# Values of two dilated units on the two column halves of the array, with probabilities scaled before they are turned

## The chip, the cores and the metric

The program runs on all 8 NeuronCores of one Trainium2 chip. Each core has a tensor engine (PE, whose loads of stationary operands are recorded apart as PEld), a vector engine (DVE), a scalar engine (ACT), GpSimd (POOL) and a queue engine (SP). The metric is the device time of one execution in microseconds, that of the slowest core; smaller is better.

## What is computed

One layer of a decoder trunk: a mixer of two attention branches and a gated feed-forward network, for a prompt of 1024 positions and for 8 sequences of 8 new tokens with a cache of 4096. The change lies in the second branch of the prompt, three groups of four 64-wide heads with dilated windows:

```python
DIL_PATTERNS = ((128, 1), (512, 4), (2048, 16))
B_HEADS, HEAD_DIM = 4, 64
# per group g and head: keys at distance dil*j, j = 0..128
sc = einsum('bdnqhe,bdnkhe->bdnhqk', qs, kb) * ATTN_SCALE
sc = where(mask, sc, -inf)
m = max(sc, -1); p = exp(sc - m); den = sum(p, -1)
o = einsum('bdnhqk,bdnkhe->bdnqhe', p / den, vb)
lse = m + log(den)
# the groups are then weighted by their softmax denominators
w = softmax(stack(lses), 0)
y = sum(w[..., None] * o, 0)            # 4 heads x 64 columns
x = x + rmsnorm((sigmoid(ga) * oa + sigmoid(gb) * (y @ w_b_up)) @ w_out, post_g)
```

Weighting the groups by their denominators is one softmax over the keys of all three groups, and so the kernel computes it: one row of scores of all groups for each head.

## The kernel before

Every core owns 128 query positions and 8 new tokens (OWN = 136 columns) and computes the keys and values that they need. `prompt` covers projection and attention, `merge_and_ffn` the rest. Each of the seven "sections" of 256 columns (three of the dilated branch, four of the differential one) is projected as keys (`k`, L985) and values (`v`, L1005), with weights and inputs split into a high and a low part, so each product is three matmuls; queries are plain f32 products (`q`, L975).

Attention goes by "units". Units 0 to 3 are the four dilated heads (BH = 4), units 4 to 11 the eight differential ones. A dilated unit has nine blocks of 128 keys (B_BLOCKS). Its steps are:

- `pair` (L1030 to L1052): scores of units n and n+1 on PE, eight blocks each into the four banks `p_scores`, the ninth of both into a `p_z` bank. ACT copies the ninth blocks into two slots of `oA` (L1326); DVE adds the mask, takes the maxima and writes `prob` (L1538, L1543) and makes the bias of the exponential (L1553).
- `exp` (L1316, ACT): exponentials of `prob` and of the ninth block in place, with row sums.
- `combine` (L1577, L1581, DVE): the sum of the two row sums and its reciprocal REC; semaphore `s_a` tells PE.
- `turn_a` (L1058, PE): the nine blocks of probabilities are transposed into a `p_t` bank, at most four at a time; ACT copies each into `aT` (L1307).
- `values` (L1067, PE): nine matmuls, the turned block (128 keys x 128 queries) stationary, 128 columns of values moving. These are two heads wide, so half of the output is not used.
- `scale` (L1600, DVE): the used 64 columns times REC, into `oB`.

`turn_ob` (L1174, PE) later transposes `oB` in two blocks, and DVE copies the result (L1697) into `obT`, which the merge reads.

The decode part runs beside this: `d_score` (L1084) and `d_values` (L1103) over pages that POOL gathers, with `d_turn` (L1090) between them, whose copy on DVE is L1630. They put four 32-wide stationary operands on the four column groups of the array.

The order of all steps is the list that `prompt_schedule` returns. Every engine walks the same list and does its part of each step, so the list is the order of the instructions on every engine. `attend_pairs` writes the order of the dilated units, `beside` mixes it into the projection of section 3 by costs in a small table, and mixes in the decode steps. There are two `p_z` banks and two `p_t` banks, taken in turn: a product waits until the product two before it was evacuated (`s_evac`), a turning step until the one two before it was copied.

Of the kernel before, what the change touches and what calls it, by code (L numbers as in the profile page):

```python
# [23 lines left out]
P = 128  # L24
# [127 lines left out]
TURNS = ("turn_k", "turn_a", "values", "d_turn", "turn_ob", "b_across", "b_spread", "b_turn", "d_pick", "d_back", "turn_o")  # L152
# [57 lines left out]
def prompt_schedule():  # L210
# [28 lines left out]
    def attend_pairs():  # L239

        steps = [("pair", 0, 0)]
        for u in range(0, BH, 2):
            v = u + 1
            steps += [("exp", u, 0), ("exp", v, 0), ("combine", u, 0)]
            steps += [("turn_a", u, g) for g in range(turns_of(u))]
            steps += [("combine", v, 0), ("values", u, 0), ("scale", u, 0)]
            steps += [("turn_a", v, g) for g in range(turns_of(v))]
            if v + 1 < BH:
                steps.append(("pair", v + 1, 0))
            steps += [("values", v, 0), ("scale", v, 0)]  # L250
        return steps
# [25 lines left out]
    def finish(u, v):  # L277
# [5 lines left out]
        steps = [("d_turn", n, 0), ("turn_ob", 0, 0), ("own_h", 0, 0), ("score", u, 0), ("d_values", n, 0)]  # L283
# [130 lines left out]
def prompt(nc, d, sb, ps, sem, keep, s_shift, s_out, block):  # L414
# [7 lines left out]
    with ctx:  # L422
# [39 lines left out]
        oB = sb(ctx, "p_oB", [P, BW])  # L462
# [40 lines left out]
        spread_dec = (oB[:, 0:P], oB[:, P:2 * P])  # L503
# [53 lines left out]
        s_step = sem("p_stat_step")  # L557
        s_bias = sem("p_bias")
# [79 lines left out]
        def stored(section):  # L638

            return 16 * 4 * (section + 1)  # L640

# [254 lines left out]
        def _(pe):  # L896
# [25 lines left out]
            for step in order:  # L922
# [130 lines left out]
                elif kind == "turn_a":  # L1053
                    pe.wait_ge(s_a, n + 1)
                    for b in range(4 * i, min(4 * i + 4, blocks_of(n))):
                        at = b * P + (n % 2 * SEQ if n < BH else 0)
                        src = oA[:, n % 2, :] if b == NT else prob[:, at:at + P]
# [136 lines left out]
        def _(act):  # L1194
# [36 lines left out]
            for step in order:  # L1231
# [69 lines left out]
                elif kind == "turn_a":  # L1301
                    j = turns.index(step)
                    act.wait_ge(s_turn, j + 1)
                    if i == 0 and n > 0:
                        act.wait_ge(s_turn, values_done(n - 1))
                    w = min(4, blocks_of(n) - 4 * i)
                    nc.scalar.activation(aT[:, 4 * i:4 * i + w, :], t_ps[j % 2][:, 0:w, :], ACT.Copy).then_inc(s_tca, 1)  # L1307
                elif kind == "exp":
# [5 lines left out]
                    if n < BH:  # L1314
                        for j, part_ in enumerate((prob[:, n % 2 * SEQ:(n % 2 + 1) * SEQ], oA[:, n % 2, :])):
# [6 lines left out]
                elif kind == "pair":  # L1322
                    act.wait_ge(s_z, j + 1)
                    if n > 0:
                        act.wait_ge(s_turn, turn("turn_a", n - 1, turns_of(n - 1) - 1))
                    nc.scalar.activation(oA[:, 0:2, :], z[:, 0:2 * P].rearrange("p (c n) -> p c n", c=2),  # L1326
# [59 lines left out]
        def _(dve):  # L1386
# [65 lines left out]
            for step in order:  # L1452
# [79 lines left out]
                elif kind == "pair":  # L1532
# [9 lines left out]
                    for c in range(2):  # L1542
                        nc.vector.tensor_tensor_reduce(oA[:, c, :], oA[:, c, :], mask[:, SEQ:SEQ + P], 1.0, NEG, ALU.add,  # L1543
# [27 lines left out]
                elif kind == "combine":  # L1571
# [4 lines left out]
                    if n < BH:  # L1576
# [4 lines left out]
                        nc.vector.reciprocal(s[:, REC:REC + 1], s[:, DEN:DEN + 1]).then_inc(s_a, 1)  # L1581
# [10 lines left out]
                elif kind == "scale":  # L1592
# [3 lines left out]
                    if n < BH:  # L1596
                        dst, src = oB[:, n * E:(n + 1) * E], o_ps[:, 0, n % 2 * E:n % 2 * E + E]
                    else:
                        dst, src = oA[:, n - BH, :], o_ps[:, 0, :]
                    nc.vector.tensor_scalar(dst, src, st[n % 4][:, REC:REC + 1], None, ALU.mult).then_inc(s_o, 1)  # L1600
# [92 lines left out]
                elif kind == "turn_ob":  # L1693
                    j = turns.index(step)
                    dve.wait_ge(s_turn, j + 1)
# [525 lines left out]
```

## Time and profile before

| | us |
|---|---|
| three runs | 598.28, 596.38, 592.18 (median 596.38) |
| profiled execution, its own time | 592.38 |
| its span on the slowest core | 590.6 |
| spans of the eight cores | 588.8 to 590.6 |
| mean granted clock of the cores, share of full speed | 0.993 to 0.996 |

The profile is of one execution on the slowest core. The span is from the first to the last instruction, and 1.8 us of the execution's own time lie around it. Times inside the span are in microseconds from its start. A matmul of f32 operands is recorded twice, as two passes, so nine matmuls are 18 records. Durations of neighbouring PE records overlap; what a step takes is read from the distance of starts or from the chain. The dilated units occupy 110 to 181 us of the span.

### The profile page before, as it was taken

The numbers are of one execution on the slowest core, as the hardware profiler recorded it, in microseconds if no ns is written. First come the engines' busy times: TensorE is split into PE (matmuls) and PEld (weight loads), VectorE is DVE, ScalarE is ACT, GpSimd is POOL, SyncE is SP. The second block draws the span as 40 slices with busy tenths as digits, with TensorE's granted clock in tenths as the row PEclk, the third lists the DMA queues.
The fourth block names the chain that finished last, engine by engine and source line by source line (L and its number), as shares of the span: only waits on it lengthen the run. The fifth ranks groups of instructions, "written<-read, shape, count | busy, mean of one in ns | idle before, by whom it ended". The sixth has DMA issues, their size and how long they took to land.

```text
span 590.6 us, 11773 instructions; the slowest of 8 cores (588.8 to 590.6 us)
## 1 busy us (share of the span) xinstructions
PE 571.9 (97%) x4788; PEld 521.9 (88%) x4788; DVE 270.3 (46%) x694; ACT 198.5 (34%) x454; POOL 96.7 (16%) x124
## 2 busy tenths in 40 slices
PE   7899999999999999999999999999999999999994
PEld 7899999888898978888888888888889999999994
DVE  2684986514554246542574344654561722221002
ACT  3784254333422334342333333334244200001110
POOL 4730220121222233231122221000000000000000
PEclk8999999999999999999999999999999999999998
DMA  7998526642737858695645535069977688888970
GB/s 201 313 300 294 151 62 195 233 143 72 214 117 240 231 154 246 224 267 145 197 163 161 198 119 166 22 193 325 308 221 251 215 280 281 283 280 282 297 264 38
DMA packets 35221, 123.21 MB, mean 209 GB/s; under 512 B 6000, under 2 KB 10000, under 8 KB 32176
## 3 DMA queue, kind: packets, MB, share of 16 engines
q1 hardware_dynamic: 25344, 83.30, 43.8%
q0 software_dynamic: 9824, 39.17, 22.2%
q8 instruction: 38, 0.62, 0.4%
q14 instruction: 15, 0.12, 0.1%
HBM read 119.94 MB, written 7.96 MB: 217 GB/s over the span
## 4 chain that ended last, share of the span: by engine, by line
PE 85%; DMA 5%; DVE 4%; ACT 3%; issue 2%; SPq 1%; DVEq 0%; ACTq 0%
PE p_z L1005 17%; PE p_z L985 16%; PE m_b L1906 13%; PE m_b L1922 7%; PE p_z L1116 5%; PE p_t L1067 4%; PE p_z L975 4%; DMA p_pages<-xT 3%; PE p_scores L1030 3%; PE m_b L1886 2%; PE p_z L1103 2%; PE p_z L1084 2%; DMA p_raw<-w_sections 2%; PE p_t L1058 1%; PE p_z L999 1%
## 5 line engine op out<-in xcount | busy, mean ns | idle before, releaser
L1005 PE MATMUL p_z<-p_whi,h_hi 128*128 128x256 f32 x328 | 95.6, 292 | 0.6 <-ACT p_val L1292 0.5
L1005 PE MATMUL p_z<-p_wlo,h_hi 128*128 128x256 f32 x328 | 92.0, 280 | 0.0
L1005 PE MATMUL p_z<-p_whi,h_lo 128*128 128x256 f32 x328 | 91.9, 280 | 0.0
L1906 PE MATMUL m_b<-m_h,ring 128*128 128x136 f32 x672 | 78.2, 279 | 0.0
L1906 PEld LDWEIGHTS m_b<-m_h,ring 128*128 128x128 f32 x672 | 78.0, 190 | 0.0
L985 PE MATMUL p_z<-h_hi,p_whi 128*128 128x344 f32 (+1 forms) x224 | 72.7, 325 | 0.0
L985 PE MATMUL p_z<-h_lo,p_whi 128*128 128x344 f32 (+1 forms) x224 | 70.4, 314 | 0.0
L985 PE MATMUL p_z<-h_hi,p_wlo 128*128 128x344 f32 (+1 forms) x224 | 70.3, 314 | 0.0
L1005 PEld LDWEIGHTS p_z<-p_whi,h_hi 128*128 128x128 f32 x328 | 61.8, 188 | 8.7 <-ACT p_val L1292 5.0
L1005 PEld LDWEIGHTS p_z<-p_wlo,h_hi 128*128 128x128 f32 x328 | 61.8, 188 | 0.0
L1005 PEld LDWEIGHTS p_z<-p_whi,h_lo 128*128 128x128 f32 x328 | 61.7, 188 | 0.0
L883 POOL DMA_INDIRECT p_pages<-cache_k,p_rows x32 | 31.8, 993 | 144.9 <-PE p_z L1084 128.5
L985 PEld LDWEIGHTS p_z<-h_hi,p_whi 128*128 128x128 f32 x224 | 42.1, 188 | 5.1 <-issue 3.3
L883 POOL DMA_INDIRECT p_pages<-cache_v,p_rows x32 | 30.4, 950 | 79.4 <-PE p_z L1103 40.2
L985 PEld LDWEIGHTS p_z<-h_hi,p_wlo 128*128 128x128 f32 x224 | 42.1, 188 | 0.0
L985 PEld LDWEIGHTS p_z<-h_lo,p_whi 128*128 128x128 f32 x224 | 42.1, 188 | 0.0
L1922 PE MATMUL m_b<-m_hid,ring 128*128 128x136 f32 x352 | 40.9, 279 | 0.0
L1922 PEld LDWEIGHTS m_b<-m_hid,ring 128*128 128x128 f32 x352 | 40.8, 190 | 0.0
L1292 ACT ACTIVATE p_val<-p_z,p_rstd 128x256 f32<-128x256 f32 x37 | 17.4, 470 | 44.8 <-PE p_z L1005 44.7
L1399 DVE TENSOR_TENSOR p_wlo<-p_raw,p_whi 128x512 fp32r<-128x512 f32 x36 | 24.5, 689 | 15.8 <-ACT p_whi L1208 15.5
L1271 ACT ACTIVATE p_kT<-p_z 128x344 f32<-128x344 f32 (+1 forms) x28 | 12.4, 444 | 54.4 <-PE p_z L985 54.4
L1962 ACT ACTIVATE m_silu<-m_gate 128x136 f32<-128x136 f32 x22 | 7.0, 316 | 64.3 <-DVE m_gate L2050 64.2
(316 smaller groups left out, 924.2 us busy)
## 6 DMA issues: line engine op xcount, KB each, us to landing
ring<-w_own SPq DMA_DIRECT2D x90, 512.0 KB, 5.3
p_raw<-w_sections SPq DMA_DIRECT2D x13, 1024.0 KB
old_win_sample<-state_win POOLq DMA_DIRECT2D x8, 512.0 KB
p_kT<-w_sections SPq DMA_DIRECT2D x3, 1024.0 KB, 11.9
p_pages<-xT SPq DMA_DIRECT2D x4, 516.0 KB, 14.9
p_prob<-w_sections SPq DMA_DIRECT2D x2, 1024.0 KB, 7.9
p_pages<-w_sections SPq DMA_DIRECT2D x2, 1024.0 KB, 8.8
p_raw<-w_own SPq DMA_DIRECT2D x4, 512.0 KB, 4.6
```

The lines of the kernel that those rows point to most:

```text
L883: pool.indirect_dma_start(pages[l % RING_A][:, j, :], None, src[:, :], bass.IndirectOffsetOnAxis(rows[:, g:g + 1], 0)).then_inc(s_page[l % ...
L975: mm = nc.tensor.matmul(z[:, 0:OWN], raw(l)[:, k, i * P:(i + 1) * P], xg[:, k, 0:OWN], start=(k == 0), stop=(k == KT - 1))
L985: mm = nc.tensor.matmul(z[:, 0:cols.stop - cols.start], a[:, k, half * P:(half + 1) * P], b[:, k, cols], start=(k == 0 and part_ == 0), st ...
L1005: mm = nc.tensor.matmul(z[:, 0:CW], a[:, k, tok], b[:, k, :], start=(k == 0 and part_ == 0), stop=(k == KT - 1 and part_ == 2))
L1030: mm = nc.tensor.matmul(scores[:, c, b * P:(b + 4) * P], qT[half, h, 0:P], key_tiles(NG + h // 2, h % 2, half, b, 4), start=True, stop=True)
L1067: mm = nc.tensor.matmul(t[:, 0, :], aT[:, b, :], val[buf][:, at, half * P:(half + 1) * P], start=(b == 0), stop=(b == blocks_of(n) - 1))
L1116: mm = nc.tensor.matmul(z[:, 0:OWN], w[:, k * P:(k + 1) * P], h_own[:, k, 0:OWN], start=(k == 0), stop=(k == KT - 1))
L1271: nc.scalar.activation(dst, z[:, 0:cols.stop - cols.start], ACT.Copy).then_inc(s_evac, 1)
L1292: nc.scalar.activation(val[buf][:, at, :], z[:, 0:CW], ACT.Copy, scale=rstd_of(tiles_of(n)[i])).then_inc(s_evac, 1)
L1399: nc.vector.tensor_tensor(w_lo[:, ks, :], raw(l)[:, ks, :], w_hi[:, ks, :].bitcast(F32), ALU.subtract).then_inc(s_wlo, 1)
L1906: mm = nc.tensor.matmul(out, w[:, k * P:(k + 1) * P], h2[:, k, :], start=(k == 0), stop=(k == KT - 1))
L1922: mm = nc.tensor.matmul(out, w[:, k * P:(k + 1) * P], hid[:, f, :], start=(f == 0), stop=(f == FB - 1))
```

## The change

The blocks of the even unit of a pair are turned into `aT` as before, those of the odd one into the free `oA` and, for the ninth, into a slot of the new tile `ninth`, which also takes the place of the two slots of `oA` for scores. Then one step `values` (on the odd unit) does both: 64 columns of values are stationary, the turned block moves, and the two units write partitions 0 to 63 and 64 to 127 of one bank. The output is already transposed, so REC can no longer be applied to its rows: DVE scales the probabilities before they are turned. `oB` has another shape, and `turn_ob` gives way to a copy.

```diff
-            steps += [("combine", v, 0), ("values", u, 0), ("scale", u, 0)]
-            steps += [("turn_a", v, g) for g in range(turns_of(v))]
+            steps += [("combine", v, 0)] + [("turn_a", v, g) for g in range(turns_of(v))]
+            steps += [("values", v, 0), ("scale", v, 0)]
             if v + 1 < BH:
                 steps.append(("pair", v + 1, 0))
-            steps += [("values", v, 0), ("scale", v, 0)]
...
-        steps = [("d_turn", n, 0), ("turn_ob", 0, 0), ("own_h", 0, 0), ("score", u, 0), ("d_values", n, 0)]
+        steps = [("d_turn", n, 0), ("own_heads", 0, 0), ("own_h", 0, 0), ("score", u, 0), ("d_values", n, 0)]
...
+        def turned_block(u, b):
+            if u >= BH or u % 2 == 0:
+                return aT[:, b, :]
+            return oA[:, b, :] if b < NT else ninth[:, 1, :]
...
                     for b in range(blocks_of(n)):
-                        buf, at = b_block(b) if n < BH else values_at(section, b)
-                        half = n // 2 if n < BH else (n - BH) % 2
-                        mm = nc.tensor.matmul(t[:, 0, :], aT[:, b, :], val[buf][:, at, half * P:(half + 1) * P],
-                                              start=(b == 0), stop=(b == blocks_of(n) - 1))
+                        if n < BH:
+                            buf, at = b_block(b)
+                            for c in range(2):
+                                col = n // 2 * P + c * E
+                                mm = nc.tensor.matmul(t[c * E:c * E + E, 0, :], val[buf][:, at, col:col + E],
+                                                      turned_block(n - 1 + c, b), start=(b == 0), stop=(b == B_BLOCKS - 1))
...
-                elif kind == "turn_ob":
-                    pe.wait_ge(s_o, BH)
-                    for pair in range(BH // 2):
-                        mm = nc.tensor.transpose(t[:, pair, :], oB[:, pair * P:(pair + 1) * P], ident[:, :])
-                    mm.then_inc(s_turn, 1)
...
-                        nc.vector.reciprocal(s[:, REC:REC + 1], s[:, DEN:DEN + 1]).then_inc(s_a, 1)
+                        nc.vector.reciprocal(s[:, REC:REC + 1], s[:, DEN:DEN + 1]).then_inc(s_step, 1)
+                        steps += 1
+                        dve.wait_ge(s_step, steps)
+                        nc.vector.tensor_scalar(ninth[:, n % 2, :], ninth[:, n % 2, :], s[:, REC:REC + 1], None, ALU.mult)
+                        own = prob[:, n % 2 * SEQ:(n % 2 + 1) * SEQ]
+                        nc.vector.tensor_scalar(own, own, s[:, REC:REC + 1], None, ALU.mult).then_inc(s_a, 1)
...
                     if n < BH:
-                        dst, src = oB[:, n * E:(n + 1) * E], o_ps[:, 0, n % 2 * E:n % 2 * E + E]
+                        nc.vector.tensor_copy(oB[:, n // 2, :], o_ps[:, 0, :]).then_inc(s_o, 2)
...
-                    nc.vector.tensor_copy(obT[:, :, 0:P], t_ps[j % 2][:, 0:BH // 2, :]).then_inc(s_tcd, 1)
+                    nc.vector.tensor_copy(obT[:, :, 0:P], oB[:, :, :]).then_inc(s_ob, 1)
```

Three places of the order follow. Line numbers of the changed kernel are 7 to 17 higher: L992 is the product of L985, L1012 that of L1005, L1065 the turning of L1058, L1104 `d_turn`, L1117 `d_values`, L1076 and L1081 the values.

The first place is PE behind the fourth product of keys of section 3. Before:

```order
L985 MATMUL p_z<-h_hi,p_wlo 128x344
L985 MATMUL p_z<-h_lo,p_whi 128x344
L1067 MATMUL p_t<-p_val,p_aT 128x128 x9
L1090 MATMUL p_t<-ident,p_dprob 128x128 x2
L985 MATMUL p_z<-h_hi,p_whi 128x344
```

and in the changed kernel:

```order
L992 MATMUL p_z<-h_hi,p_wlo 128x344
L992 MATMUL p_z<-h_lo,p_whi 128x344
L1104 MATMUL p_t<-ident,p_dprob 128x128 x2
L1065 MATMUL p_t<-ident,p_prob 128x128 x4
L992 MATMUL p_z<-h_hi,p_whi 128x344
```

The values of unit 0 are gone from here, and the first four blocks of unit 1 are now turned directly behind `d_turn`, one product of keys earlier than before.

The second place is DVE at the same time: `d_values` (L1634, L1635), `combine` of unit 1 and the copy of `d_turn`. Before:

```order
L1634 COPY p_dden<-p_dst 128x1
L1635 COPY p_dkeep<-p_dval 128x256
L1577 TENSOR_TENSOR p_st<-p_st 128x1
L1581 RECIPROCAL p_st<-p_st 128x1
L1630 COPY p_dkeep<-p_t 128x256
L1600 TENSOR_SCALAR p_oB<-p_t,p_st 128x64
```

and in the changed kernel:

```order
L1651 COPY p_dden<-p_dst 128x1
L1652 COPY p_dkeep<-p_dval 128x256
L1647 COPY p_dkeep<-p_t 128x256
L1589 TENSOR_TENSOR p_st<-p_st 128x1
L1593 RECIPROCAL p_st<-p_st 128x1
L1596 TENSOR_SCALAR p_ninth_blocks<-p_ninth_blocks,p_st 128x128
L1598 TENSOR_SCALAR p_prob<-p_prob,p_st 128x1024
```

`combine` stood ahead of the copy of `d_turn` and now stands behind it, with two scalings at its end.

The third place is PE at the second pair's scores. Before, they stood ahead of the values of unit 1 and of all value products of section 3:

```order
L1042 MATMUL p_z<-p_kT,p_qT 128x128
L1067 MATMUL p_t<-p_val,p_aT 128x128 x9
L999 MATMUL p_z<-p_raw,xg 32x256 x8
L1005 MATMUL p_z<-p_whi,h_hi 128x256
L1005 MATMUL p_z<-p_whi,h_lo 128x256
```

and in the changed kernel they stand behind the first of those products, `d_values` and `d_turn`:

```order
L1012 MATMUL p_z<-p_wlo,h_hi 128x256
L1117 MATMUL p_z<-p_pages,p_dkeep 32x256 x8
L1104 MATMUL p_t<-ident,p_dprob 128x128 x2
L1049 MATMUL p_z<-p_kT,p_qT 128x128
L1055 MATMUL p_scores<-p_kT,p_qT 128x512 x2
```

Between these scores and the next value product, which before were 9 + 8 matmuls, one product (24 matmuls), `d_values` and `d_turn`, nothing is left.

## Rows read from the trace of the kernel before

**Rows 1.** The page, busy time of each engine (share of the span, instructions)
```profile
PE 571.9 (97%) x4788; PEld 521.9 (88%) x4788; DVE 270.3 (46%) x694; ACT 198.5 (34%) x454; POOL 96.7 (16%) x124
```
**Rows 2.** Chain that ended last, 108 to 182 us: start, us, what
```profile
119.35 1.00 PE p_z L1084 x16
120.35 3.98 PE p_z L985 x24
...
129.83 2.01 PE p_t L1067 x18
...
132.06 3.79 PE p_z L985 x24
...
144.42 2.21 PE p_t L1067 x18
...
152.02 2.83 PE p_z L1005 x24
...
167.44 2.01 PE p_t L1067 x18
...
178.74 2.21 PE p_t L1067 x18
```
**Rows 3.** Timeline of PE: start, us, engine line op
```profile
154.79 0.38 PE L1012 MATMUL p_z<-p_decpart,p_decsum 128*8 128x256 f32 x1
...
155.01 0.38 PE L1012 MATMUL p_z<-p_decpart,p_decsum 128*8 128x256 f32 x1
...
156.30 0.38 PE L1005 MATMUL p_z<-p_whi,h_hi 128*128 128x256 f32 x1
```
**Rows 4.** Timelines of DVE, ACT and PE at the first pair [idle before <-releaser]
```profile
113.27 1.23 DVE L1538 CUSTOM_DVE_ANT_0 p_prob<-p_scores,p_mask 128x1024 f32<-128x1024 f32 x1 [1.68 <-PE p_scores L1048]
...
116.56 1.15 ACT L1316 ACTIVATE p_prob<-p_prob,p_st 128x1024 f32<-128x1024 f32 x1 [2.77 <-DVE p_st L1553]
...
118.09 1.14 ACT L1316 ACTIVATE p_prob<-p_prob,p_st 128x1024 f32<-128x1024 f32 x1
...
118.22 0.16 DVE L1577 TENSOR_TENSOR p_st<-p_st 128x1 f32<-128x1 f32 x1 [0.78 <-ACT p_oA L1316]
118.41 0.17 DVE L1581 RECIPROCAL p_st<-p_st 128x1 f32<-128x1 f32 x1
...
118.72 0.63 PE L1058 MATMUL p_t<-ident,p_prob 128*128 128x128 f32 x4 [1.53 <-DVE p_st L1581]
```
**Rows 5.** Groups by line and form, DVE: xcount | busy us, mean ns
```profile
L1590 DVE SCALAR_TENSOR_TENSOR p_prob<-p_prob,p_st 128x1024 f32<-128x1024 f32 x8 | 10.3, 1284 | 0.3
...
L1709 DVE TENSOR_SCALAR p_dval<-p_dkeep,p_dden 128x256 f32<-128x256 f32 x1 | 0.4, 354 | 0.0
```
**Rows 6.** Timeline of PEld and DVE at `d_turn`
```profile
131.56 0.25 PEld L1090 LDWEIGHTS p_t<-ident,p_dprob 128*128 128x128 f32 x2
...
132.44 0.27 DVE L1600 TENSOR_SCALAR p_oB<-p_t,p_st 128x64 f32<-128x64 f32 x1
```
**Rows 7.** Timeline of PEld where unit 1 is turned
```profile
136.96 0.14 PEld L1058 LDWEIGHTS p_t<-ident,p_oA 128*128 128x128 f32 x1 [0.49 <-ACT p_aT L1307]
```
**Rows 8.** Timeline of ACT, evacuation of a value product
```profile
155.42 0.46 ACT L1289 ACTIVATE vnA<-p_z,p_rstd 8x256 f32<-8x256 f32 x1 [1.81 <-PE p_z L1012]
155.80 0.45 ACT L1292 ACTIVATE p_val<-p_z,p_rstd 128x256 f32<-128x256 f32 x1
```
**Rows 9.** Timelines of PEld and ACT where unit 3 ends
```profile
177.67 0.59 PEld L1103 LDWEIGHTS p_z<-p_pages,p_dkeep 128*32 128x32 f32 x16 [0.16 <-issue]
...
178.09 0.27 ACT L1307 ACTIVATE p_aT<-p_t 128x128 f32<-128x128 f32 x1
```
**Rows 10.** Windows: us, PE, PEld, DVE, ACT, POOL busy, granted clock, DMA share, GB/s
```profile
10.00:14.00 4.00, 3.52 (x15) 3.53 (x16) 2.88 (x4) 1.89 (x4) 2.10 (x3) 0.58 0.98 257
...
118.70:121.00 2.30, 2.28 (x24) 1.55 (x25) 0.55 (x2) 1.82 (x6) 0.35 (x1) 1.00 0.00 0
```
**Rows 11.** Timeline of PE at its longest wait
```profile
10.47 1.45 PE L912 MATMUL p_scores<-h_hi,p_whi 128*128 128x376 f32 x4 [3.01 <-ACT h_hi L1229]
```

More of the change, by code:

```diff
@@ L151 @@
 PRODUCTS = ("q", "k", "v", "pair", "d_score", "d_values", "gate", "b_score", "b_values", "b_pick")
-TURNS = ("turn_k", "turn_a", "values", "d_turn", "turn_ob", "b_across", "b_spread", "b_turn", "d_pick", "d_back", "turn_o")
+TURNS = ("turn_k", "turn_a", "values", "d_turn", "b_across", "b_spread", "b_turn", "d_pick", "d_back", "turn_o")
 GATES = U_GATE
@@ L461, in prompt @@
         oA = sb(ctx, "p_oA", [P, AH, P])
-        oB = sb(ctx, "p_oB", [P, BW])
+        oB = sb(ctx, "p_oB", [P, BH // 2, P])
+        ninth = sb(ctx, "p_ninth_blocks", [P, 2, P])
         norm = sb(ctx, "p_norm", [P, 2 * AH])
@@ L1056, in _ @@
                         at = b * P + (n % 2 * SEQ if n < BH else 0)
-                        src = oA[:, n % 2, :] if b == NT else prob[:, at:at + P]
+                        src = ninth[:, n % 2, :] if b == NT else prob[:, at:at + P]
                         mm = nc.tensor.transpose(t[:, b - 4 * i, :], src, ident[:, :])
@@ L1064, in _ @@
                     for b in range(blocks_of(n)):
-                        buf, at = b_block(b) if n < BH else values_at(section, b)
-                        half = n // 2 if n < BH else (n - BH) % 2
-                        mm = nc.tensor.matmul(t[:, 0, :], aT[:, b, :], val[buf][:, at, half * P:(half + 1) * P],
-                                              start=(b == 0), stop=(b == blocks_of(n) - 1))
+                        if n < BH:
[4 more added lines that the diff above has]
+                                                      turned_block(n - 1 + c, b), start=(b == 0), stop=(b == B_BLOCKS - 1))
+                        else:
+                            buf, at = values_at(section, b)
+                            half = (n - BH) % 2
+                            mm = nc.tensor.matmul(t[:, 0, :], aT[:, b, :], val[buf][:, at, half * P:(half + 1) * P],
+                                                  start=(b == 0), stop=(b == NT - 1))
                     mm.then_inc(s_turn, 1)
@@ L1303, in _ @@
                     act.wait_ge(s_turn, j + 1)
-                    if i == 0 and n > 0:
+                    if i == 0 and n > 0 and (n >= BH or n % 2 == 0):
                         act.wait_ge(s_turn, values_done(n - 1))
                     w = min(4, blocks_of(n) - 4 * i)
-                    nc.scalar.activation(aT[:, 4 * i:4 * i + w, :], t_ps[j % 2][:, 0:w, :], ACT.Copy).then_inc(s_tca, 1)
+                    dst = aT[:, 4 * i:4 * i + w, :]
+                    if n < BH and n % 2 == 1:
+                        dst = oA[:, 4 * i:4 * i + w, :] if i < 2 else ninth[:, 1:2, :]
+                    nc.scalar.activation(dst, t_ps[j % 2][:, 0:w, :], ACT.Copy).then_inc(s_tca, 1)
                 elif kind == "exp":
@@ L1755, in _ @@
             dve.wait_ge(s_tcd, len(by_dve))
-        keep["own heads turned"] = s_tcd, by_dve.index(("turn_ob", 0, 0)) + 1
+        keep["own heads copied"] = s_ob, 1
         keep["heads turned"] = s_tcd, len(by_dve)
@@ L1870, in mean_of @@
                 mm.then_inc(s_mean, 1)
-            pe.wait_ge(*keep["own heads turned"])
+            pe.wait_ge(*keep["own heads copied"])
             pe.wait_ge(*keep["evacuated"])
```

20 lines of the change are left out of this document (10 added, 10 removed).

## The prediction

> **What bounds the kernel now.** I read the page first. PE is busy for 571.9 of 590.6 us and no other engine for half of it [rows 1], so the time goes by what PE issues and by where PE waits. I then read the chain of waits between 108 and 182 us, where the dilated units lie. It runs along PE from step to step [rows 2] and leaves it at one place: behind the first pair's scores it goes to DVE (mask, maxima), ACT (exponential), DVE (reciprocal) and back, and PE waits 1.53 us for that reciprocal [rows 4]. Everything else that DVE and ACT do for the units hides behind products of 2.8 to 4.0 us [rows 2]. So the change has two sides: what PE issues less, and where the longer or later work of DVE and ACT comes out from behind the products. No later wait of this stage is for something that comes at a fixed time, so a microsecond gained or lost here is one at the end.
>
> **What PE saves.** The four values steps take 2.01 + 2.21 + 2.01 + 2.21 = 8.44 us of the chain [rows 2], 18 records of 0.11 us each and a little more before a step of another shape. Now there are two steps of 36 records, each with 64 stationary columns. The question is whether the two column halves work at once. `d_score` shows it for four quarters: a record of 256 columns on one column group starts 0.22 us after the one before [rows 3], so 16 of them one after another would be 3.5 us, and they take 1.00 [rows 2]; four lanes at 4 x 0.22 = 0.88 and 0.12 to drain. The product behind it is 3.98 instead of 3.79 us [rows 2], 0.19 more to fill again. I take two lanes: 18 x 0.11 = 1.98, and 0.3 for drain and fill, 2.28 for a pair and 4.56 for both. Saved: 8.44 - 4.56 = 3.9 us. The bounds are no drain and fill at all (4.5 saved) and one lane, 36 x 0.11 = 3.96 and 0.3 for a pair, 8.5 for both (nothing saved).
>
> The Trainium skill (TensorE: Matmul & The Clock Gate, "Part 3: Packing small matmuls") speaks for less: three column tiles there give a speedup of 2.38 and not 3. By that share, 0.79 of the lanes, two halves would save an estimated 3.1 us instead of 3.9. The four lanes of `d_score` reach 3.5 / 1.00, and I go by the trace.
>
> `turn_ob` was two transposes, 0.25 us for two of that kind [rows 6]. Its copy on DVE stays as a copy from another place, far from any wait. Sum of what PE saves: 4.1 us.
>
> **The scaling on DVE.** `combine` of a dilated unit gets a `tensor_scalar` of 128 elements and one of 1024. No row shows one of 1024. The same form with 256 elements takes 354 ns, and the nearest of that length, with two tensor operands, 1284 ns [rows 5]. From 0.35 to 1.28 I take 0.8, since four times the 256 can't be more than 1.4 and holds the start-up four times. The small one adds 0.2 and a step between semaphores is 0.19 (118.22 to 118.41 [rows 4]). So `s_a` comes 1.0 us later.
>
> The Trainium skill (VectorE: DVE Perf Modes, "The perf-mode tier table") says that fp32 `tensor_scalar` within SBUF goes at twice the rate of `tensor_tensor`; by it the 1024 would be an estimated 0.75. The 354 ns fit that.
>
> Place A, unit 0: PE already waits there for the reciprocal [rows 4]. The wait grows by the whole 1.0 (0.6 to 1.5 by the bounds).
>
> **What moves.** Place B, unit 1. Its `combine` was done long before PE turned it. Now PE issues `d_turn`, then at once the turning of unit 1, while DVE has the copy of `d_turn` ahead of `combine`. From the load of `d_turn` to the DVE instruction behind its copy it is 132.44 - 131.56 = 0.88 us [rows 6]. Then 0.19 to the reciprocal, 0.19 to the small scaling, 0.2, 0.8 for the large one, and 118.72 - 118.58 = 0.14 to PE [rows 4]: 2.4 us. Without a wait PE would turn 0.35 after that load (two transposes and the 0.1 between load and matmul). So PE waits 2.0 us, with the product of keys behind it and nothing to fill the gap. Given back: the nine transposes of unit 1 stood together and waited 0.49 for a bank [rows 7]; now four go before a product and five behind it, and this wait goes, -0.5.
>
> Place C, the second pair. Its scores stood ahead of values, the first value product, `d_values` and `d_turn`, some 6 us of PE work. Now the second value product follows at once. ACT must do exp of unit 2 before it evacuates that product. By the first pair's rows, from DVE's start on the scores to ACT's exponential it is 116.56 - 113.27 = 3.29, the exponential of one unit takes ACT 118.09 - 116.56 = 1.53 [rows 4], and the evacuation 156.25 - 155.42 = 0.83 [rows 8]: 5.65 us after the scores. The third value product needs that bank. PE gets there after one product and `d_score`, 156.30 - 152.02 = 4.28 us [rows 2, 3]. PE waits 1.4 us. DVE has unit 2 scaled about 3.29 + 1.53 + 0.19 + 0.19 + 0.2 + 0.8 = 6.2 us after the scores, a little later for a rotation of keys ahead of it, and PE asks at 5.65 + 2.83 = 8.5: no wait there.
>
> Place D, unit 3: again the turning directly behind `d_turn`, with `combine` behind its copy. The same 2.0 us; no bank wait is given back.
>
> Place E: the values of units 2 and 3 now stand directly behind the last transpose, where `d_values` stood. They need ACT's copy, which ends at 178.36, and PE was free at 177.67 [rows 9]: 0.7 us.
>
> Not on the path: `oB` is written once a pair; ACT's copies into `oA` go without a wait for earlier values; the page loads of POOL hang on decode steps that keep their distances.
>
> **The sum.** Costs: 1.0 + 2.0 - 0.5 + 1.4 + 2.0 + 0.7 = 6.6. Savings 4.1. Net +2.5 us. On the profiled execution (592.38, of it 590.6 span) that is 594.9. The runs shown spread by more than this: the mean of the three and the profiled one is 594.8, their median 596.38. I put the forecast on the mean, 597.3. Its own range: the large scaling on the path three times gives -1.4 to +1.4, the lanes -0.6 to +0.8, the runs' spread 3.
>
> **Rivals.**
> 1. The new waits don't show, because something I take for in order is not late (A, B, C, D, E all nil). Then PE keeps its savings and the bank wait: -4.1 - 0.5 = -4.6, 590.2. For it: most of DVE's time is idle (busy 270.3 of 590.6 [rows 1]). Against it: the order of DVE at place B is fixed, and PE has no work between. Under 1% even so.
> 2. The slower side: the two column halves don't work at once, since each needs its own 64-column load and its own moving block. Then the values cost 8.5 as before and nothing is saved but `turn_ob`: +2.5 + 3.9 = +6.4, 601.2, 1.1% slower. It decides as soon as a record starts 0.11 us and not 0.055 us after the one before. Against it stand the four lanes of `d_score` [rows 2, 3]; for it, that those share one kind of moving block of 256 columns and a load of only 32.
> 3. The waits cost clock. After a wait of 3.01 us [rows 11] the mean granted clock from 10 to 14 us was 0.58 [rows 10], mostly the lower level of 1.2 GHz, and 0.42 x 4 = 1.7 us of work were lost. Behind the 1.53 us at the first pair it was 1.00 [rows 10]. Waits of 2.0 (B, D) or 2.5 us (A, 1.53 + 1.0) lie between. If all three cost 1.7: +2.5 + 5.1 = +7.6, 602.4.
> 4. The change does less than it says because costs and savings cancel to within half a microsecond, for instance with D covered by a later `d_turn`: 594.8. It can't be told from the forecast by the time, only by the places.
>
> **How the numbers follow.** Forecast 0.62, rival 1 0.14, rival 2 0.09, rival 3 0.08, rival 4 0.07. About 1% (6 us) is what a measurement of this kernel can tell from no change. The forecast (+0.4%), rivals 1 and 4 lie within it; rivals 2 and 3 just beyond, and the runs' own spread puts some of the forecast there too, a little of rival 1 on the other side. Faster by over 1% 0.05, within 1% 0.81, slower 0.14. The range goes from the forecast to rival 1 and to rival 2 with the spread of the runs: 590.5 to 602.5.
>
> **What would show it.** In the profile after: L1076 with 72 records in two steps of 2.2 to 2.4 us each (rival 2: over 4). PE waits for the large scaling (L1598) three times, 2.5 us at the first pair and about 2.0 behind two of the `d_turn`; PE waits 1.4 us for ACT's evacuation ahead of the third value product of section 3; 0.7 for the ninth block's copy before the second values step. The large scaling at 0.75 to 0.95 us. A granted clock of 1.00 from 116 to 190 us (rival 3: a stretch at 0.5). The stage from 108 us to the end of section 3's values is longer by 2 to 3 us, and everything behind is shifted by the same. The prediction is wrong if the waits at B and D are under 1 us, or if the shift at the end differs from that of the stage.

## The result, and the profile after

Over 41 runs of each kernel, taken in turns, the changed one takes 1.0058 times as long as the one before, with a 95% interval of 1.0044 to 1.0072. That is +3.4 us, slower by a little over half a per cent. The interval in microseconds is 2.6 to 4.3. In some executions, of either kernel, all cores of one die run at a lower clock throughout; the times of such executions, and the cores of such a die in a profile, are left out of the ratio and of everything below. The median is 597.2 us after (22 runs) and 594.1 us before (35 runs). The profiled execution took 597.52 us, 595.7 of it the span of the slowest core.

The page of the changed kernel, busy time of each engine and the chain by engine:

```profile
PE 571.1 (96%) x4786; PEld 519.5 (87%) x4786; DVE 273.3 (46%) x700; ACT 199.2 (33%) x454; POOL 95.4 (16%) x124
...
PE 83%; DVE 6%; DMA 5%; ACT 3%; issue 2%; SPq 1%; DVEq 0%; ACTq 0%
```

PE is 0.8 us less busy than before [rows 1] and the span is 5.1 us longer, so PE waits more. The spans and clocks by core:

```profile
core 1: 593.5 us, clock 0.991
core 2: 594.7 us, clock 0.991
core 3: 591.9 us, clock 0.995
core 4: 591.3 us, clock 0.997
...
core 7: 595.7 us, clock 0.988
```

The spread among the cores has grown: 588.8 to 590.6 before, 591.3 to 595.7 now, and the longest span has the lowest clock. So the reading is made first on core 4, whose clock is full behind every wait, and then on core 7, the slowest. What PE of core 4 waits for, total, times, longest:

```profile
PE p_t L1065 <- DVE p_prob L1598: 6.0, 3, 2.3
...
PE p_z L1012 <- ACT p_val L1301: 1.8, 4, 1.3
...
PE p_t L1076 <- ACT p_ninth_blocks L1319: 0.7, 1, 0.7
```

These are the places A, B and D (the first line), C (the second, of which 0.5 in three short pieces is elsewhere) and E (the third). Before, the same core had one wait of 1.36 us for the reciprocal and one of 0.25 us for a bank. PE's timeline at both ends of the stage, first of the kernel before on core 4, then of the changed kernel on core 4:

```profile
110.61 0.69 PE L1048 MATMUL p_scores<-p_kT,p_qT 64*128 64x512 f32 x1
...
180.31 0.37 PE L1005 MATMUL p_z<-p_whi,h_hi 128*128 128x256 f32 x1
```

```profile
109.24 0.69 PE L1055 MATMUL p_scores<-p_kT,p_qT 64*128 64x512 f32 x1
...
178.50 0.29 PE L1076 MATMUL p_t<-p_aT,p_val 128*64 128x128 f32 x1 [0.67 <-ACT p_ninth_blocks L1319]
178.51 0.33 PE L1076 MATMUL p_t<-p_oA,p_val 128*64 128x128 f32 x1
178.64 0.27 PE L1076 MATMUL p_t<-p_aT,p_val 128*64 128x128 f32 x1
178.67 0.27 PE L1076 MATMUL p_t<-p_oA,p_val 128*64 128x128 f32 x1
178.75 0.27 PE L1076 MATMUL p_t<-p_aT,p_val 128*64 128x128 f32 x1
...
181.62 0.39 PE L1012 MATMUL p_z<-p_whi,h_hi 128*128 128x256 f32 x1
```

From the first scores to the first value product behind the last values step (and behind `d_values`, which both stages hold) it was 69.70 us and is now 72.38: +2.68. Behind it turning `oB` is gone: from there to the end of the span core 4 takes 409.9 us before and 409.7 after. That makes +2.5 us on a core whose clock is full. This stage length is the best measure in this case: on seven of the eight cores of before it is 69.68 to 69.70, on the last 69.86. Among the full-clock cores of one changed kernel it differs by up to 0.4 us, most of it in the first wait, so small differences are read from the cores with the shortest stage. Within the step of the values the two halves' records start 0.03 us apart here, 0.01 in the first pair's step, and the pairs 0.11 us apart.

The account of those 2.68 us on core 4, by the distance of starts:

| | before | after | difference |
|---|---|---|---|
| waits of PE | 1.36 + 0.25 | 2.34 + 1.85 + 1.28 + 1.86 + 0.67 | +6.39 |
| values steps | 2.01 + 2.20 + 2.01 + 2.03 | 2.12 + 2.12 | -4.01 |
| `d_turn`, four in the stage | 0.73 | 1.31 | +0.58 |
| turning the four units | 4.53 | 4.24 | -0.29 |

Where the wait at B comes from stands in DVE's own timeline, again on core 4:

```profile
129.24 0.42 DVE L1647 COPY p_dkeep<-p_t 128x256 f32<-128x256 f32 x1 [3.88 <-PE p_t L1104]
129.58 0.15 DVE L1589 TENSOR_TENSOR p_st<-p_st 128x1 f32<-128x1 f32 x1
129.76 0.16 DVE L1593 RECIPROCAL p_st<-p_st 128x1 f32<-128x1 f32 x1
129.96 0.29 DVE L1596 TENSOR_SCALAR p_ninth_blocks<-p_ninth_blocks,p_st 128x128 f32<-128x128 f32 x1
130.16 0.75 DVE L1598 TENSOR_SCALAR p_prob<-p_prob,p_st 128x1024 f32<-128x1024 f32 x1
```

DVE stood idle for 3.88 us until PE had done `d_turn`, and only behind the copy of that came the four instructions of `combine`, 1.33 us from the first start to the last end.

Now the slowest core. The chain that ended last on core 7 of the changed kernel, in order of time:

```profile
118.21 0.29 DVE p_ninth_blocks L1596
118.50 0.67 DVE p_prob L1598
119.31 0.63 PE p_t L1065 x4
119.94 1.38 PE p_z L1098 x16
121.31 5.13 PE p_z L992 x24
...
128.14 3.77 PE p_z L992 x24
...
132.16 0.42 DVE p_dkeep L1647
132.88 0.29 DVE p_ninth_blocks L1596
133.17 0.67 DVE p_prob L1598
133.98 1.01 PE p_t L1065 x4
134.99 4.97 PE p_z L992 x24
...
145.47 2.12 PE p_t L1076 x36
```

DVE's scalings are on the chain now, as the prediction says, and right behind two of the waits the same product of keys takes 5.13 and 4.97 us, where between them it takes 3.77. Windows of 8 us behind both waits, on core 7 and then on core 4; the third column from the end is the granted clock:

```profile
119.30:127.30 8.00, 7.99 (x60) 6.15 (x60) 0.74 (x3) 2.15 (x7) 1.86 (x2) 0.79 0.44 129
134.00:142.00 8.00, 8.00 (x52) 7.24 (x53) 0.42 (x1) 1.80 (x4) 0.19 (x1) 0.79 0.01 3
```

```profile
117.90:125.90 8.00, 7.97 (x71) 6.46 (x72) 1.09 (x5) 3.31 (x10) 2.80 (x3) 1.00 0.41 126
131.00:139.00 8.00, 7.95 (x62) 7.21 (x63) 0.73 (x3) 2.89 (x8) 1.39 (x2) 1.00 0.03 9
```

Core 7 was partly at the 1.2 GHz level behind A and B, core 4 at 2.4 GHz throughout. Its stage takes 75.49 us, 3.11 more than that of core 4: 1.6 us for each drop. On the two other cores that dropped, the stage is 1.6 and 2.0 longer for one drop, of which up to 0.5 are longer waits. The time is that of the slowest of eight cores, so such drops come on top of the +2.5.

### The profile page after: what moved, and what is told of

The parts are those of the page before. It is cut to its first block, busy times and chain, and to the rows that moved or that the text cites. A ratio compares the mean times of both kernels' runs of the same rounds, so it can differ in the third digit from the quotient of the medians.

```text
span 595.7 us, 11768 instructions; the slowest of 8 cores (591.3 to 595.7 us)
## 1 busy us (share of the span) xinstructions
PE 571.1 (96%) x4786; PEld 519.5 (87%) x4786; DVE 273.3 (46%) x700; ACT 199.2 (33%) x454; POOL 95.4 (16%) x124
## 4 chain that ended last, share of the span: by engine, by line
PE 83%; DVE 6%; DMA 5%; ACT 3%; issue 2%; SPq 1%; DVEq 0%; ACTq 0%
PE p_z L1012 17%; PE p_z L992 16%; PE m_b L1922 13%; PE m_b L1938 7%; PE p_z L1130 5%; PE p_z L982 3%; DMA p_pages<-xT 3%; PE p_scores L1037 3%; PE p_t L1081 3%; PE m_b L1902 2%; PE p_z L1117 2%; PE p_z L1098 2%; DMA p_raw<-w_sections 2%; PE p_t L1065 2%; PE p_z L1006 1%
## 5 line engine op out<-in xcount | busy, mean ns | idle before, releaser
L1012 PE MATMUL p_z<-p_whi,h_hi 128*128 128x256 f32 x328 | 95.7, 292 | 1.8 <-ACT p_val L1301 1.8
L1012 PE MATMUL p_z<-p_wlo,h_hi 128*128 128x256 f32 x328 | 92.0, 280 | 0.0
L1012 PE MATMUL p_z<-p_whi,h_lo 128*128 128x256 f32 x328 | 91.9, 280 | 0.0
L992 PE MATMUL p_z<-h_hi,p_whi 128*128 128x344 f32 (+1 forms) x224 | 73.9, 330 | 0.0
L992 PE MATMUL p_z<-h_lo,p_whi 128*128 128x344 f32 (+1 forms) x224 | 71.3, 318 | 0.0
L992 PE MATMUL p_z<-h_hi,p_wlo 128*128 128x344 f32 (+1 forms) x224 | 71.3, 318 | 0.0
L1012 PEld LDWEIGHTS p_z<-p_whi,h_hi 128*128 128x128 f32 x328 | 61.7, 188 | 10.5 <-ACT p_val L1301 6.2
L1012 PEld LDWEIGHTS p_z<-p_wlo,h_hi 128*128 128x128 f32 x328 | 61.8, 188 | 0.0
L1012 PEld LDWEIGHTS p_z<-p_whi,h_lo 128*128 128x128 f32 x328 | 61.8, 188 | 0.0
L992 PEld LDWEIGHTS p_z<-h_hi,p_whi 128*128 128x128 f32 x224 | 43.1, 193 | 5.2 <-issue 3.7
L992 PEld LDWEIGHTS p_z<-h_hi,p_wlo 128*128 128x128 f32 x224 | 43.0, 192 | 0.0
L992 PEld LDWEIGHTS p_z<-h_lo,p_whi 128*128 128x128 f32 x224 | 42.9, 192 | 0.0
```

Source lines behind the costliest of these rows:

```text
L992: mm = nc.tensor.matmul(z[:, 0:cols.stop - cols.start], a[:, k, half * P:(half + 1) * P], b[:, k, cols], start=(k == 0 and part_ == 0), st ...
L1012: mm = nc.tensor.matmul(z[:, 0:CW], a[:, k, tok], b[:, k, :], start=(k == 0 and part_ == 0), stop=(k == KT - 1 and part_ == 2))
```

## The experiments

All are compared by the stage length as above, the shortest among the cores with full clock behind the waits ("cores" counts them) to within 0.05 us, and by times beside those of the kernel before on the same chip. The two measures differ by what the clock does.

| kernel | stage, us | cores | against after | against before |
|---|---|---|---|---|
| before | 69.70 | 8 | -2.7 | |
| after | 72.38 | 5 | | +2.7 |
| combine of units 1 and 3 ahead | 69.3 | 2 | -3.1 | -0.4 |
| pair ahead | 70.99 | 3 | -1.4 | +1.3 |
| both ahead | 67.83 | 9 | -4.5 | -1.9 |
| halves in turn | 75.5 | 3 | +3.1 | +5.8 |
| before, scaled ahead | 70.67 | 7 | | +1.0 |
| no large scaling | 70.42 | 6 | -2.0 | +0.7 |
| order and split | 66.60 | 6 | -5.8 | -3.1 |
| waits filled | 72.22 | 2 | -0.2 | +2.5 |
| order, split, filled | 66.54 | 8 | -5.8 | -3.2 |

### e1_combine_ahead

`combine` of units 1 and 3 moves up in the list, ahead of the product that stands before `d_turn`:

```diff
+        for v in range(1, BH, 2):
+            out.remove(("combine", v, 0))
+            at = out.index(("turn_a", v, 0))
+            while out[at][0] not in ("k", "v"):
+                at -= 1
+            out.insert(at, ("combine", v, 0))
```

> The changed kernel, with combine of units 1 and 3 moved ahead of the product that stands before d_turn; everything else as changed. Theory of order (my prediction): PE waits 1.85 us behind d_turn at units 1 and 3 only because DVE has combine behind the copy of d_turn; both waits go, 3.7 us, and the time falls from +3.4 to about -0.3 us against before (ratio 0.998 to 1.002). The wait at unit 0 (2.3 to 2.5 us) and that ahead of the third value product (1.3 us) stay, and some cores still lose clock behind the first. Rival theory (the loss lies in the new values steps and their drains, or in DVE's added work as such): moving combine changes nothing, ratio stays near 1.006.

One run took 594.69, beside a median of 594.23 of before (five). PE's waits on core 4:

```profile
PE p_t L1076 <- DVE p_prob L1609: 3.1, 2, 2.3
PE p_z L1023 <- ACT p_val L1312: 1.8, 4, 1.3
```

B is gone. At D 0.8 us are left, because at unit 3 DVE also has a rotation of keys to do ahead of the scalings; the expectation had both waits gone. The stage is 3.1 us shorter for 1.85 + 1.11 = 2.96 us of waits: the waits at B and D are a matter of place in DVE's queue, and come off in full. The time shows less, and in this profile the clock of four of the six cores kept fell behind the wait at A.

### e2_pair_ahead

The second pair's scores go back ahead of the values:

```diff
-            steps += [("values", v, 0), ("scale", v, 0)]
             if v + 1 < BH:
                 steps.append(("pair", v + 1, 0))
+            steps += [("values", v, 0), ("scale", v, 0)]
```

> The changed kernel, with the second pair's scores again ahead of the values of unit 1. Theory of order: the exponential of unit 2 is again early on ACT, the third value product waits no more, 1.3 to 1.8 us less; the waits for the scaling at units 0, 1 and 3 stay at 2.4, 1.85 and 1.9 us: ratio 1.002 to 1.004. Rival: ACT now holds its copy of the ninth blocks until the values of unit 1 are done, and this delays evacuations as much as it saves: ratio stays near 1.006.

Ratio to before 1.0038 (1.0020 to 1.0056). PE's waits on core 0:

```profile
PE p_t L1065 <- DVE p_prob L1598: 6.1, 3, 2.3
...
PE p_z L1012 <- ACT p_val L1301: 0.5, 3, 0.2
```

Of the wait for ACT's evacuation only the 0.5 in short pieces is left; C was 1.28 and the stage is 1.4 shorter. The ratio agrees in size, though its interval touches that of the changed kernel.

### e3_both_ahead and e12_both_ahead_again

Both edits at once. The first set gives only the stage, the second times as well.

> Both moves of order together: combine of units 1 and 3 ahead, the second pair's scores ahead of the values of unit 1. Theory of order: 3.7 + 1.5 = 5.2 us less than the changed kernel, -1.8 us against before, ratio 0.995 to 0.999, and what is left of PE's waits is 2.4 us at unit 0 and 0.7 us at the ninth block of unit 3. If the rival theory holds (the values steps themselves cost the time), ratio near 1.006.

> The same kernel as e3_both_ahead, for an interval: combine of units 1 and 3 ahead, and the second pair's scores ahead of values. Theory (of the added waits B and C go, 1.85 and 1.3 us, and D falls from 1.9 to 0.8): 4 us less than the changed kernel, so 0.996 to 0.998 of the kernel before. Rival (the waits are not additive, other work is late next): 1.000 or more.

The stage is 67.83 us, 4.5 less than that of the changed kernel and 1.9 less than before: the two gains (3.1 and 1.4) add up. The second set has a ratio of 0.9959 (0.9922 to 0.9995), about 2.4 us less than before.

### e6_before_scaled_ahead

The kernel before, with DVE scaling the probabilities ahead of their turning, and the scaling of the output made a copy. The values steps stay as they were.

```diff
-                        nc.vector.reciprocal(s[:, REC:REC + 1], s[:, DEN:DEN + 1]).then_inc(s_a, 1)
+                        nc.vector.reciprocal(s[:, REC:REC + 1], s[:, DEN:DEN + 1]).then_inc(s_step, 1)
+                        steps += 1
+                        dve.wait_ge(s_step, steps)
+                        nc.vector.tensor_scalar(oA[:, n % 2, :], oA[:, n % 2, :], s[:, REC:REC + 1], None, ALU.mult)
+                        own = prob[:, n % 2 * SEQ:(n % 2 + 1) * SEQ]
+                        nc.vector.tensor_scalar(own, own, s[:, REC:REC + 1], None, ALU.mult).then_inc(s_a, 1)
```

> The kernel before, its order and its nine-matmul values kept, with the probabilities of units 0 to 3 scaled ahead of their turning and scale a plain copy. My prediction of place A: only unit 0 has no cover, PE's wait there grows from 1.5 to 2.4 or 2.5 us, the other three scalings hide: +1.0 us, ratio 1.001 to 1.003; and if the wait of 2.4 us costs the slowest core its clock for a while as in the changed kernel's profile, up to +2.7 us, 1.0045. Rival (DVE's work slows other engines or the scalings are late at all four units): +2 to +4 us with waits at several units.

Two runs took 594.86 and 597.01, beside a median of 594.23. On core 4 PE waits for a scaling once:

```profile
PE p_t L1058 <- DVE p_prob L1586: 2.3, 1, 2.3
```

The stage grows by 0.97 us, place A alone; the scalings of the other three units cost nothing in the old order. So the work added to DVE costs 1.0 us, and it is the order that makes it and the old `combine` show at B and D.

### e7_no_large_scaling

The changed kernel without the scaling of the 1024 probabilities of each dilated unit (it leaves this part of the computation out):

```diff
-                        nc.vector.tensor_scalar(ninth[:, n % 2, :], ninth[:, n % 2, :], s[:, REC:REC + 1], None, ALU.mult)
-                        own = prob[:, n % 2 * SEQ:(n % 2 + 1) * SEQ]
-                        nc.vector.tensor_scalar(own, own, s[:, REC:REC + 1], None, ALU.mult).then_inc(s_a, 1)
+                        nc.vector.tensor_scalar(ninth[:, n % 2, :], ninth[:, n % 2, :], s[:, REC:REC + 1], None,
+                                                ALU.mult).then_inc(s_a, 1)
```

> The changed kernel without the scaling of the 1024 probabilities of units 0 to 3 (that part of the computation is left out; the ninth blocks are still scaled). The scaling lies on PE's path at units 0, 1 and 3, with 0.67 us each: the waits fall from 2.34, 1.85 and 1.9 to about 1.7, 1.2 and 1.2, the time by 2.0 us; and with waits of 1.7 no core loses clock behind the first pair, which is up to 1.7 us more on the slowest core: ratio 0.999 to 1.002. Rival (the waits are due to the order alone and the scaling hides behind it): waits and time unchanged, 1.006.

Three runs took 594.0, 594.76 and 595.36, beside one of 594.82. PE's waits on core 4:

```profile
PE p_t L1065 <- DVE p_ninth_blocks L1596: 4.1, 3, 1.7
PE p_z L1012 <- ACT p_val L1301: 1.8, 4, 1.3
```

The three waits fall from 6.0 to 4.1 us, 0.66 each, and the stage by 2.0: one large scaling costs 0.66 us where it is on the path. (It takes 0.75 from start to end, but its first 0.09 lie under the end of the small one.) Of the wait at B, 1.2 us remain. They come from where `combine` stands, behind the copy of `d_turn`: in e1 they are gone.

### e5_halves_in_turn

The same 36 records, but all nine blocks of one unit and then all nine of the other, so the column halves no longer alternate:

```diff
-                    for b in range(blocks_of(n)):
-                        if n < BH:
-                            buf, at = b_block(b)
-                            for c in range(2):
+                    if n < BH:
+                        for c in range(2):
+                            for b in range(blocks_of(n)):
+                                buf, at = b_block(b)
```

> The changed kernel, with the 36 records of a values step issued half by half (all nine blocks of the first unit, then all of the second) and not block by block; same operands, same halves, same result. If the saving comes from the two column halves working at once, this order gives it up: neighbouring records are in the same half, 0.11 us apart, each step takes 3.9 to 4.2 us and not 2.1 to 2.2, and the kernel is 3.6 to 4.0 us slower than the changed one: ratio to before about 1.012. If the saving comes from the smaller load (64 columns), or if PE overlaps the halves whatever the order, the steps stay at 2.2 us and the ratio at 1.006.

One run took 602.21, beside 594.82. The chain of core 4:

```profile
183.50 3.74 PE p_t L1076 x36
187.24 1.00 PE p_z L1118 x16
```

The two steps take 3.69 and 3.67 us by starts instead of 2.12, and the stage is 3.1 us longer; 3.6 to 4.0 had been expected, for steps of 3.9 or more. The two halves do work at once, but only where matmuls of one half and of the other follow each other in turn. This kernel is nearly rival 2: of the 4.0 us that the values steps save, 3.1 hang on the alternation, and 0.9 stay without it, since two steps of 3.7 are still less than four of 2.0 to 2.2.

### e8_order_and_split and e11_order_and_split_again

The experiments point to a better order. This is `e3_both_ahead` with `combine` of the odd unit ahead of the second turning step of the even one, `d_values` ahead of the last values step (place E), and the large scaling in two halves, so that PE can turn the first four blocks after the first half (A). The ninth block is scaled last, with a signal of its own:

```diff
-            at = out.index(("turn_a", v, 0))
-            while out[at][0] not in ("k", "v"):
-                at -= 1
-            out.insert(at, ("combine", v, 0))
+            out.insert(out.index(("turn_a", v - 1, 1)), ("combine", v, 0))
+            at = out.index(("values", v, 0))
+            if out[at - 1][0] == "turn_a" and out[at + 1][0] == "d_values":
+                out[at:at + 2] = [out[at + 1], out[at]]
...
+                        for first in (0, SEQ // 2):
+                            own = prob[:, n % 2 * SEQ + first:n % 2 * SEQ + first + SEQ // 2]
+                            half_ = nc.vector.tensor_scalar(own, own, s[:, REC:REC + 1], None, ALU.mult)
+                            if first == 0:
+                                half_.then_inc(s_a, 1)
```

> Both moves of order, combine of unit 3 one step further ahead, the scaling in two halves with a signal behind the first (PE turns the first four blocks while DVE scales the rest), and d_values of step 3 again ahead of the values of unit 3. Theory: PE's wait at unit 0 is 1.8 us, at units 1 and 3 none, none for the ninth block. Sum: wait at unit 0 +0.3 to +0.5 against before, savings 3.9 + 0.2 + 0.5: 3.8 to 4.2 us faster than before, ratio 0.993 to 0.995. Rival: the values steps save less than 3.9 and what is left shows no gain: 0.998 to 1.002.

> The same kernel as e8_order_and_split, for an interval. Both theories: 0.993 of the kernel before (0.991 to 0.996), some 4 us less, if the single reading of that run holds. A ratio above 0.997 would say that the gain was a matter of that one chip and run.

The first set has one run, 591.04 beside 594.82; in the second the ratio is 0.9945 (0.9904 to 0.9985), 3.3 us less than before. PE's waits on core 4:

```profile
PE p_t L1080 <- DVE p_prob L1613: 1.9, 1, 1.9
PE p_t L1039 <- DVE p_dkeep L1666: 1.7, 4, 0.7
```

Only A is left, at 1.9 instead of 2.3, and one small wait for `d_turn`'s copy is new (0.7): DVE's scalings now stand ahead of it. The expectation had no such wait, and so 3.8 to 4.2 us where 3.3 were gained.

### e9_filled_waits and e10_order_split_filled

Matmuls of ones into the bank that is about to be written stand ahead of the wait, 9, 7 and 7 of them at A, B and D of the changed kernel, and 6 at A of the kernel of e8:

```diff
+                    if i == 0 and n in (0, 1, 3):
+                        for _ in range(9 if n == 0 else 7):
+                            nc.tensor.matmul(t[:, 0, :], keep["ones"][:, :], keep["ones"][:, :], start=True, stop=True)
```

> The changed kernel, with 9, 7 and 7 matmuls of ones put into the waits at units 0, 1 and 3 (0.22 us each, 2.0, 1.5 and 1.5 us in waits of 2.34, 1.85 and 1.9); they come ahead of the wait, so the transposes start when they did. Theory (the waits themselves cost 2.3 us net on every core, and the granted clock that falls behind them on some cores, 0.79 over 8 us, costs the slowest core another 1.7): no core shows a clock under 1.0 between 116 and 140 us, spans of all cores lie at 591.3 to 592, ratio to before 1.003 to 1.005. Rival (the clock falls for another reason, such as what all cores draw at this time): the same share of cores, about one in three, shows 0.79, and the ratio stays at 1.006.

> e8_order_and_split with six matmuls of ones ahead of the one wait that is left (1.9 us, unit 0). Theory (such waits cost some cores the upper clock level): the wait shows as about 0.5 us, no core of an undisturbed die has a granted clock under 1.00 behind it, and the time of the slowest core is 0 to 1.5 us under that of e11. Rival (the clock falls whatever stands in the wait, or the fill delays the turning): clock at 0.79 on one to three cores as without the fill, or a time 0.5 us or more above e11.

PE of e9 in windows over A and over B on core 4 (columns as above):

```profile
115.00:125.00 10.00, 9.76 (x88) 8.02 (x87) 2.67 (x11) 5.36 (x16) 2.43 (x3) 1.00 0.32 105
129.00:139.00 10.00, 9.79 (x78) 8.83 (x77) 2.40 (x9) 3.39 (x10) 1.80 (x2) 1.00 0.14 31
```

The waits at A, B and D that were 2.34, 1.85 and 1.86 us now show as 0.2 each, and the stage is 0.2 us shorter; the wait at A of e10 shows as 0.5. The clock is full on the two cores of e9 that are kept and on all eight of e10. By itself that says little: it is full on the four cores of e11 too, the same order without the fill, and fell on two of four in e8. Of e9 there is one run, 597.31 beside 594.82. For e10 the ratio to before is 0.9932 (0.9903 to 0.996), 4.0 us less: four runs of 590.82 to 591.47, beside three of 591.15 to 592.57 for e11. That is 0.9 us by the medians, and the intervals overlap.

The spans and mean clocks of all cores in all executions say more. Here are those with a mean clock above 0.98, and how many of them have 0.991 or less. One fall costs 1.6 of some 590 us, which takes 0.003 off the mean clock, so the last column follows the falls roughly:

| kernel | chip | cores | mean span, us | 0.991 or less |
|---|---|---|---|---|
| before | 9, 15, 7 | 220 | 590.69 | 50 (23%) |
| after | other runs | 298 | 593.68 | 143 (48%) |
| before | 15 | 58 | 590.81 | 16 (28%) |
| order and split (e8) | 15 | 32 | 587.88 | 21 (66%) |
| waits filled (e9) | 15 | 36 | 593.01 | 8 (22%) |
| before | 7 | 68 | 590.81 | 14 (21%) |
| order and split (e11) | 7 | 34 | 587.88 | 17 (50%) |
| order, split, filled (e10) | 7 | 42 | 587.35 | 9 (21%) |

With open waits of 1.9 us and more, about half of the cores or more have the low clock; with the waits filled, as few as in the kernel before. That holds on both chips, so the waits do cost the clock. For e9 it also gives the size: its mean core is 2.2 us slower than that of before, where the changed kernel's is 3.0 slower, and of the 0.8 between them only 0.2 is the shorter stage. Of two kernels that differ in the fill alone, e10 is 0.5 us faster than e11 by the mean of the cores. The expectation for e9 was too narrow all the same: its cores lie between 590.8 and 595.6 us and not within 591.3 to 592, since the clock falls elsewhere too.

## How often a wait cost the clock

From the profiles of all kernels, the waits of PE in this stage, and whether the 8 us behind them had a clock near 0.8:

| wait, us | with a drop | of |
|---|---|---|
| 1.20 to 1.53 | 0 | 48 |
| 1.68 to 2.06 | 10 | 58 |
| 2.34 to 2.62 | 17 | 50 |

The same wait of 2.34 us drops the clock on one core and not on another of the same execution, so the length alone doesn't decide. And a wait is not needed for it. On 15 of the 82 cores of these profiles the clock fell at 47 to 50 us of the span, more than 60 us ahead of the stage; on core 7 of e10:

```profile
30.00:49.50 19.50, 19.50 (x172) 19.27 (x171) 14.48 (x18) 13.41 (x26) 5.49 (x8) 1.00 0.99 298
49.50:52.90 3.40, 3.40 (x18) 3.40 (x17) 2.52 (x5) 1.83 (x4) 0.84 (x2) 0.50 1.01 269
```

The columns are those of the windows above. PE had been busy for all of the 19.5 us ahead, and in the second row the clock is at 1.2 GHz. Such a core comes to the stage late, at 111.3 to 113.4 us, and it is the slowest core of e10's profile. None of them fell again in the stage: at A, with 2.34 us or more to wait, it was 0 of 10 of these cores and 17 of the 40 others. No run shows why.

Over 24 executions of the changed kernel the fastest core takes 592.0 us on average and the slowest 595.8; over nine of the kernel before, 589.3 and 592.9. The fastest core is 2.6 us later than before, the slowest 2.9, and the mean of all cores 3.0.

## Why the prediction was right, and where it was not

- **The net of PE and DVE** was +2.5 us and is +2.5 on a core with full clock: the stage +2.7 (it said 2 to 3), and 0.2 less behind it. That it agrees to a tenth is luck: the waits came out 0.5 us smaller than predicted, and the terms below on the bank and `d_turn` take the 0.5 back.
- **Values on two halves**: 2.28 us a pair, measured 2.12. The saving is 4.0 us instead of 3.9: the two new steps take 0.3 less than worked out, and the four old ones, 8.25 by starts and not the 8.44 of the chain, 0.2 less. The halves in turn take 3.67 us by starts, so alternation gives 3.67 / 2.12 = 1.73. The Trainium skill (TensorE: Matmul & The Clock Gate, "Part 3: Packing small matmuls") has a speedup of 2.38 for three column tiles, 0.79 of the lanes, which would be an estimated 1.58 for two; the trace is above it. The 3.1 us that the prediction worked out from it takes 0.79 of the saving; 0.79 of the lanes makes a pair an estimated 3.96 / 1.58 = 2.5 us, and 3.4 us saved.
- **Scaling**: the large one was put at 0.8 us and the start of the small one 0.2 ahead of it; they are 0.75 and 0.20 in the timeline at B. Leaving the large one out gives back 0.66.
- **A, B, C, D, E**: 1.0, 2.0, 1.4, 2.0 and 0.7 us, measured 0.98, 1.85, 1.28, 1.86 and 0.67, each at the place and for the instruction that the prediction named. B, C and most of D come back when the order alone is undone (e1, e2), E goes in e8, and A is there in the kernel before as soon as it scales (e6), so they are causes and not only rows.
- **The bank wait** given back was 0.5 us, and was 0.25, on every core of before. The row used [rows 7] is the idle time of the loads (PEld), which ran ahead of the matmuls; PE itself stood for 0.25.
- **Missing from the sum**: `d_turn` costs 0.58 us more in all. It takes 0.37 or 0.38 us where a wait or the second pair's scores stand behind it, as at three of its four places now, and 0.14 to 0.22 elsewhere; when the wait at B goes (e1) it is 0.22 there, and when the scores move ahead too (e3) 0.19 at their old place. Turning the units in smaller pieces gives 0.29 back.
- **Rival 3 came true in part**, and this is the step that failed. The prediction took the clock to hold or to fall at all three places together, and asked for 1.00 from 116 to 190 us. On the profiled slowest core it fell behind two of the three waits, on two other cores behind one, on five behind none. A drop costs 1.6 us, near the 1.7 worked out. A middle case, some cores dropping once, was missing. It fits the 0.5 us between +2.5 and the +3.0 of the mean core, which the fill of e9 takes away; the ratio's +3.4 has an interval from 2.6 to 4.3, and what it holds beyond 3.0 can't be told.
- **The level**: the forecast of 597.3 lies on the measured 597.2 by luck, as two errors offset. The mean of four runs, 594.8, is 0.7 us above the median of 35, and the net was 0.9 us too small.
- **Rivals 1, 2 and 4**: the waits show, the halves overlap, and D is not covered. The shift at the end differs from that of the stage by 0.2 us, for `turn_ob`, which the prediction has in its sum and not in its last paragraph.

The idea itself isn't what makes the kernel slower. Costs were 6.4 us of waits and 0.3 of turning for 4.2 of savings, and 4.5 of the costs are only order (e3): with `combine` and `pair` further ahead, the same two halves make the kernel a little faster than before, 2.4 us with an interval that ends just under nothing gained.

What stays open: what decides whether a 2.3 us wait costs a core the clock, why the clock falls at 48 us on some cores with PE busy, and whether the fill is worth more than the 0.5 us of the mean core.

## What to carry to other kernels

When a step is made longer on a helping engine, price its place in that engine's queue and not only its duration: here 0.66 us of scaling became a wait of 1.85, because `combine` had slid behind the copy of an unrelated step. Small matmuls on two column halves pay if they are issued alternately (4.0 us saved), and much less one half after the other (0.9). A new wait of 2 us on the bounding engine can cost more than its length: 0.5 us on the mean core here, for three such waits.

## What the runs showed of the hardware

- Two matmuls of 64 stationary columns on different column halves start 0.01 to 0.04 us apart; 36 records take 2.12 us if the halves alternate and 3.67 if not.
- The granted clock fell behind 10 of 58 waits of PE of 1.68 to 2.06 us (the shortest 1.85) and behind 17 of 50 of 2.34 to 2.62, and each fall costs 1.6 us. The share of cores with a mean clock of 0.991 or less was 48 to 66% in three kernels with open waits, and 22 and 21% in two with matmuls of ones in the waits.
- It fell as well on a core whose PE had been busy without a break for 19.5 us.
- A `tensor_scalar` of 128x1024 in f32 takes 0.75 us, against 1284 ns for `SCALAR_TENSOR_TENSOR` of this size [rows 5].
